# Host-side layout of weights and activations for a hybrid encoder step: transposed inputs, contiguous 512 KB weight units, norms from summed squares

### What does this kernel compute?

```python
xn  = rmsnorm(x, g_mix);  split = xn @ w_in            # 11368 columns
A   = mlstm(q, k, v, i, f)        # 8 heads of 128, chunks of 64, state C (8 x 128 x 128), n, m
B   = topk_attention(...)         # indexer picks keys, 8 query heads, 2 kv heads
mkv = rmsnorm(mem, g_mem) @ w_mem_kv                   # 256 memory tokens, 2 x 1024 columns
C   = softmax(cq @ mem_k / 16) @ mem_v                 # 4 heads of 256
h   = x + (sum_b sigmoid(G_b(xn)) * (branch_b @ w_branch[b])) @ w_out
y   = h + (silu(conv(gate)) * conv(value)) @ w_down    # [gate|value] = rmsnorm(h) @ w_up, 2 x 5632
return rmsnorm(y), keys, values, index keys, C, n, m, conv state, mem_k, mem_v
```

### What does the change do?

Numpy lays out every input as the program wants it and rearranges outputs afterwards. On the chip:
- Every weight unit is one contiguous 512 KB block, 4 KB per partition.
- `memT` and `xT` arrive channel-major; gains, conv rows, `n`, cached keys and the state C arrive turned. No turn of an input is left, nor those for the outputs `mem_k`, `k`, `kidx`. The scratch write of `xT` is gone; `hT` is read from the input.
- Square sums: ScalarE squares 4 channel tiles at a time, VectorE sums them over tiles (`square_part`, `square_sum`), and TensorE sums over channels by a product with ones (`square_sums`). The inverse root is taken on rows of 258 and 320 values, and `xn_lo` is made on VectorE (`x_lo`).
- Memory keys are multiplied in units of 4 x 128 x 256 like the values (two halves of one bank), and the order is all memory heads (32 units, k and v of head 0 alternating), then the 8 query tiles. `CHD * 5` tiles become `CHD * 4`.
- In `a_values` the product is `k_weighted x [v | 1]`, 129 columns wide, in place of the two sets of three.

```diff
-C_TILES = [(kind, h, e) for part in (("k0", "v0", "k1", "v1", "q0", "q1"), ("k2", "v2", "q2"), ("k3", "v3", "q3"))
+KV_UNITS = [(kind, 0, n) for n in range(4) for kind in "kv"] + [(kind, h, n) for h in range(1, CHD) for kind in "kv"
+                                                              for n in range(4)]
+MEM_SUM, X_SUM = 7, 19
@@ sync
+            mem_half(0, mem_first)
+            sp.dma_start(first[:, 0:4, :].rearrange("p k c -> p (k c)"), a["w_mem"][0][:, 0:4 * P]).then_inc(raw_first, 16)
+            mem_half(1, mem_in[0])
...
+            after = {1: (lambda: mem_chunk(1),), 3: (lambda: mem_chunk(2), identity), 5: (lambda: mem_chunk(3),),
+                     8: (lambda: x_chunk(0),), 9: (lambda: x_chunk(1),), 10: (lambda: x_chunk(2),), 11: (lambda: x_chunk(3),),
+                     14: (columns,), 20: (tables,)}
@@ tensor
+            pe.wait_ge(ident_in, 16)
+            for j, (kind, h, un) in enumerate(KV_UNITS):
+                if j == MEM_SUM:
+                    square_sums(0, NMEM)
+                if j == X_SUM:
+                    square_sums(1, T)
...
-                mm(M[3][:, P:2 * P], v[0], w[0], True, False)
-                mm(M[3][:, P:2 * P], v[1], w[1], False, True)
-                mm(M[3][:, 2 * P:3 * P], v[2], w[2])
-                mm(M[3][:, 384:385], w[0], K[:, C_ONE:C_ONE + 1], True, False)
-                mm(M[3][:, 384:385], w[1], K[:, C_ONE:C_ONE + 1], False, True)
-                mm(M[3][:, 385:386], w[2], K[0:TS, C_ONE:C_ONE + 1]).then_inc(a_s1, 1)
+                mm(M[3][:, 0:P + 1], w[0], v1[0], True, False)
+                mm(M[3][:, 0:P + 1], w[1], v1[1], False, True)
+                mm(M[3][:, P + 1:2 * P + 2], w[2], v1[2]).then_inc(a_s1, 1)
@@ vector
+            after = {0: (lambda: square_part(0, NMEM),), 1: (lambda: mem_los(4), lambda: mem_los(5)),
...
+                     7: (mem_inverse,), 16: (lambda: square_part(7, T), lambda: square_sum(1, T)), 18: (x_inverse,),
+                     19: (lambda: x_scaled(0), lambda: x_scaled(1)), 26: (lambda: x_lo(6),), 27: (lambda: x_lo(7),)}
+            after.update({10 + 2 * c: (lambda c=c: square_part(4 + c, T),) for c in range(3)})
+            after.update({20 + q: (lambda q=q: x_lo(q), lambda q=q: x_scaled(q + 2)) for q in range(6)})
```

More of the change, by code:

```diff
@@ L731, in _ @@
                 tile_x(pl, t, 2 * t, c0=CH if 1 <= t < 5 else 0)
-                if t < 3:
-                    (c_scores, c_probsT, c_values)[t](CHD - 1)
+                for name, h in C_SLOTS.get(2 * CHD + t, ()):
+                    stages[name](h)
                 if t == 4:
@@ new lines, in _ @@
+            after.update({9 + 2 * c: (lambda c=c: x_squares(c),) for c in range(4)})
+            after.update({19 + q: (lambda q=q: x_hi(q),) for q in range(8)})
+            stages = {"scores": c_exps, "probs": c_pT0, "values": c_his}
+            for j in range(U_CQ):
+                split(pl, j)
+                for f in after.get(j, ()):
+                    f()
+                kind, h = KV_LAST.get(j, ("", 0))
+                if kind == "v":
+                    b = pl.bank(2 * h + 1)
+                    act.wait_ge(t_inv, 1)
+                    act.wait_ge(w_used, pl.through(j))
+                    act.activation(mv[:, h, 0, :], G[b][:, 0:256], ACT.Identity, scale=mnv[:, 0:1])
+                    act.activation(mv[:, h, 1, :], G[b][:, 256:512], ACT.Identity, scale=mnv[:, 1:2]).then_inc(bank_read[b], 1)
+                    act.wait_ge(bank_read[b], pl.bank_read(2 * h + 1))
@@ L1162, in _ @@
                     act.copy(kTs[:, t - 5, PAST:SS], G[b][:, TP:T]).then_inc(bank_read[b], 1)
-                if t < 3:
-                    (c_exps, c_pT0, c_his)[t](CHD - 1)
+                for name, h in C_SLOTS.get(2 * CHD + t, ()):
+                    stages[name](h)
                 if t == 0:
@@ L1568, in _ @@
+            after.update({10 + 2 * c: (lambda c=c: square_part(4 + c, T),) for c in range(3)})
+            after.update({20 + q: (lambda q=q: x_lo(q), lambda q=q: x_scaled(q + 2)) for q in range(6)})
+            stages = {"scores": c_softmax, "probs": c_pT1, "values": c_los}
+            for j in range(U_CQ):
+                split(pl, j)
+                for f in after.get(j, ()):
+                    f()
+                kind, h = KV_LAST.get(j, ("", 0))
                 if kind == "k":
-                    dve.wait_ge(w_used, pl.through(j + 1))
+                    b = pl.bank(2 * h)
+                    dve.wait_ge(w_used, pl.through(j))
@@ L1682, in _ @@
                     swap(0, [rt[:, 0, :]], [ki2[:, :]], SWAP64)
-                if t < 3:
-                    (c_softmax, c_pT1, c_los)[t](CHD - 1)
+                for name, h in C_SLOTS.get(2 * CHD + t, ()):
+                    stages[name](h)
                 if 2 <= t < 6:
```

849 lines of the change are left out of this document (344 added, 505 removed).

### What did one profiled run look like?

One profiled execution on the slowest core, in us unless ns is written; L12 is line 12 of the kernel. 1 busy time (PEld: TensorE's weight loads), 2 busy tenths in 40 slices (PEclk: granted clock), 3 DMA queues, 4 the chain that ended last, 5 costly groups with the idle time before them and its releaser, 6 DMA issues.

```text
span 2215.9 us, 40780 instructions
## 1 busy us (share of the span) xinstructions
PE 2179.5 (98%) x14943; PEld 2154.6 (97%) x14943; DVE 1241.3 (56%) x1966; ACT 917.8 (41%) x1563; POOL 109.5 (5%) x157
## 2 busy tenths in 40 slices
PE   7799999999999999999999999999999999999998
PEld 7799999999999999999999999999999999999998
DVE  5544755455664444444445566656666566656675
ACT  5443443333343233323324444444444444444455
POOL 0301310000310000000000000000000000000000
PEclk9899999999999999999999999999999999999999
DMA  8656455554445555555565555455545555455544
GB/s 251 194 150 164 134 161 138 143 145 126 124 116 138 148 147 152 152 147 148 152 180 161 146 149 149 126 161 153 151 134 156 164 146 146 140 156 151 151 134 126
DMA packets 613173, 333.10 MB, mean 150 GB/s; under 512 B 17877, under 2 KB 608461, under 8 KB 612433
## 3 DMA queue, kind: packets, MB, share of 16 engines
q1 hardware_dynamic: 609201, 315.64, 51.3%
q0 software_dynamic: 3584, 10.81, 1.6%
q10 hardware_dynamic: 288, 5.24, 0.6%
HBM read 322.29 MB, written 9.37 MB: 150 GB/s over the span
## 4 chain that ended last, share of the span: by engine, by line
PE 95%; ACT 1%; DVE 1%; DMA 1%; issue 1%; POOL 0%; SPq 0%; ACTq 0%; DVEq 0%
PE bank L582 29%; PE bank L583 29%; PE bank L584 29%; PE bank L615 4%; PE bank L612 1%; PE bank L606 1%; PE bank L608 1%; PE bank L607 1%; PE bank L961 1%; PE bank L962 1%; PE bank L960 1%; DMA hT<-xT_scratch 0%; DVE w_lo L1430 0%; ACT w_hi L1008 0%; DMA mem_tokens<-in_mem_prompt 0%
## 5 line engine op out<-in xcount | busy, mean ns | idle before, releaser
L582 PE MATMUL bank<-xn_hi,w_hi 128*128 128x320 f32 (+1 forms) x3088 | 957.2, 310 | 2.8 <-DVE w_lo L1430 2.8
L584 PE MATMUL bank<-xn_hi,w_lo 128*128 128x320 f32 (+1 forms) x3088 | 952.5, 308 | 0.0
L583 PE MATMUL bank<-xn_lo,w_hi 128*128 128x320 f32 (+1 forms) x3088 | 952.4, 308 | 0.0
L1430 DVE TENSOR_TENSOR w_lo<-w_raw,w_hi 128x1024 fp32r<-128x1024 f32 x626 | 742.1, 1222 | 346.6 <-ACT w_hi L1008 344.9
L1008 ACT CAST w_hi<-w_raw 128x1024 fp32r<-128x1024 f32 x626 | 631.6, 1047 | 175.8 <-PE bank L584 154.7
L582 PEld LDWEIGHTS bank<-xn_hi,w_hi 128*128 128x128 f32 x3088 | 579.9, 188 | 5.5 <-DVE w_lo L1430 2.2
L583 PEld LDWEIGHTS bank<-xn_lo,w_hi 128*128 128x128 f32 x3088 | 580.0, 188 | 0.4
L584 PEld LDWEIGHTS bank<-xn_hi,w_lo 128*128 128x128 f32 x3088 | 579.9, 188 | 0.0
L583 PE MATMUL bank<-y_lo,w_hi 128*128 128x320 f32 x616 | 189.9, 308 | 0.0
L584 PE MATMUL bank<-y_hi,w_lo 128*128 128x320 f32 x616 | 189.9, 308 | 0.0
L582 PE MATMUL bank<-y_hi,w_hi 128*128 128x320 f32 x616 | 189.9, 308 | 0.0
(11 more groups left out here) (376 smaller groups left out, 2202.7 us busy)
## 6 DMA issues: line engine op xcount, KB each, us to landing
w_raw<-in_w_in SPq DMA_DIRECT2D x208, 512.0 KB, 4.2
w_raw<-in_w_up SPq DMA_DIRECT2D x176, 512.0 KB, 4.6
w_raw<-in_w_down SPq DMA_DIRECT2D x64, 512.0 KB, 4.0
w_raw<-in_w_branch SPq DMA_DIRECT2D x48, 512.0 KB, 4.0
w_raw<-in_w_mem_kv SPq DMA_DIRECT2D x32, 512.0 KB, 5.0
w_raw<-in_w_out SPq DMA_DIRECT2D x32, 512.0 KB, 4.3
w_raw<-in_w_down SPq DMA_DIRECT2D x64, 192.0 KB, 3.4
decays<-gate_scratch POOLq DMA_DIRECT2D x16, 208.0 KB, 5.3
```

The costliest lines, as they stand in the source:

```text
L582: pe.matmul(out, h, hi[:, k0 + k, c0:n], start=un == 0 and k == 0, stop=False)
L583: pe.matmul(out, h, lo[:, k0 + k, c0:n], start=False, stop=False)
L584: last = pe.matmul(out, l, hi[:, k0 + k, c0:n], start=False, stop=un == len(units) - 1 and k == nk - 1)
L1430: dve.tensor_tensor(wlo[:, pl.slot(j), :, :], raw[:, pl.slot(j), :, :], f32(whi[:, pl.slot(j), :, :]), ALU.subtract).then_inc(w_lo, 1)
```

### How long did it take before?

| | us |
|---|---|
| median of 3 runs (2218.94 to 2220.22) | 2220.09 |
| the profiled execution's own time | 2217.48 |
| its span, first to last instruction | 2215.9 |
| TensorE busy in the span | 2179.5 |
| VectorE / ScalarE / GpSimd busy | 1241.3 / 917.8 / 109.5 |

### Did it help?

Run time went down by 1.5%.

The changed kernel takes 2185.99 us (median of 4, from 2185.43 to 2187.03) against 2220.15 (4 runs, 2218.94 to 2220.34): a ratio of 0.9848, 95% interval 0.9836 to 0.986. That is 1.5% faster, 2 us above the predicted 2184 and inside the range. The profiled execution took 2185.43 us, with a span of 2183.9 us.

A forecast was written before the change was run, and what follows sets the result against it. TensorE's own work was taken to set the time. From a span of 2215.9 us, -27.1 + 0.2 - 13.6 + 1.2 + 3.0 gave 2179.6; with 1.6 outside the span and 2.6 for the median, 2184 us, range 2176 to 2192.

The forecast's parts named there:

- The likeliest case: Whole kernel: the forecast of 2184 us, 1.6% faster, own range 2180 to 2188, chance 0.62.
- 1, the start: Lead-in: constants queued behind 3.9 MB hold TensorE's first product until 13.1 us, replacing 40.15 us of lead-in: -27.1 us.
- Rival A: Start: constants land early and don't hold it, first product at 7.3 us, about 2179 us; chance 0.17.
- 2, the clock: TensorE's start: one slow stretch costing 2.5 us replaces the 2.3 us lost after the old waits: +0.2 us.
- No second fall: Sign for TensorE's clock: slow products for some 5 us from the start, then granted clock 1.0 throughout.
- 3, the work removed: TensorE outside the lead-in: turns at 0.11 us each and one-column products at 0.84 us per head go: -13.6 us.
- 4, the sums: TensorE: two added sums over channels, fp32 products of 256 and 320 columns and two of one column: +1.2 us.
- 5, the new waits: Prologue: TensorE waits for splits behind the inverse roots, 1.1 and 1.0 us in the token norm, 0.2 in memory's: +3.0 us.
- Later stages: The tail and everything after the heads: taken as unchanged, 0 us.
- Rival B: Token norm: VectorE cannot keep the pace and the start is late, 2191 us; chance 0.15.
- C: Prologue: TensorE still idles some 38 us because the norm needs all tokens, about 2219 us, no change; chance 0.02.
- D: Weight stream: 4 KB rows slower than 512-byte rows starve TensorE, 2380 us at 140 GB/s; chance 0.04.

The follow-up runs named there:

- the two kernels that let TensorE start then: Changed kernel with the constants issued second instead of behind eight transfers: 2184.76 us; or with TensorE waiting for them only at its first ones-product: 2184.86 us.
- the second profile: The changed kernel itself, unedited, measured and profiled again in the series of experiments: 2185.95 us.
- the cheaper sums: Changed kernel with VectorE's ten strided reductions of squares replaced by two contiguous additions each: 2184.7 us.
- The last experiments: Changed kernel with constants awaited at unit 7, pairwise sums, two-part token read, unit 21's split inside the token root: 2179.73 us; also unit 10's inside the memory root, scaling later: 2176.4.
- the late wait: Changed kernel with no transfer moved, TensorE waiting for the constants ahead of its first ones-product (unit 7), not its first product: 2184.86 us.
- the two steps together: On late constants wait, pairwise sums, two-part token read: unit 21's split inside the token root, 2179.73 us; then unit 10's inside the memory root, scaling one unit later, 2176.4.

### Why was the prediction right, point by point?

The likeliest case came true. The predicted span was 2179.6 us and the measured one 2183.9. The 4.3 us between them are 1.6 in the first product, 1.5 in the memory units and 1.2 behind them. The median added only 0.6 to the profiled execution and not 2.6: by luck this took 2 us off the miss, and the agreement to 2 us is better than the sum earned.

*1, the start* (-27.1): right in mechanism, too good by 1.6 us. TensorE's first row waits for `shape_consts` at 14.69 us, not 13.1. With the lower of the two rates that it weighed, 294 GB/s, its own sum would have been 16.1 (2.0 + 13.3 + 0.8). The row shows neither: between 2 and 14.7 us the DMA engines moved 343 GB/s on average, 267 up to 8 us and 411 after. Rival A saw rightly that the data are there before 8 us; the two kernels that let TensorE start then show that it would not have given 2179 but 2184.8, and for the most part not because of the transfers, which it named, but because of VectorE ahead of the memory's sum, which no part of the prediction had as the next limit at the start.

*2, the clock* (+0.2): the start cost 1.7 us of slow pace in the first profile and 2.3 in the second, for 2.5 predicted. "No second fall" was wrong for the profiled execution at 83 us, though that fall moved the first query product by only some 0.15 us, and right there for the second one, where the clock fell elsewhere (below).

*3, the work removed* (-13.6): right. 0.84 us a head by the six products, 0.11 us for each transpose put back. Of all terms it is the one worked out from rows of the same operations.

*4, the sums* (+1.2): the units behind the two sums began 0.80 and 1.02 us late, the latter with 0.31 of waiting: 1.5 us.

*5, the new waits* (+3.0): right in place and kind, with sizes off. The parts that it gives, 1.1, 1.0 and 0.2, add up to 2.3; for the 0.7 more it has no row. 1.1 and 1.0 us were predicted ahead of units 21 and 22; the second profile shows 1.77 and 0.77, and 0.7 and 0.3 ahead of units 10 and 19, 3.5 in all. Two things were left out. One is VectorE's reductions, which the prediction did not cost at all: 2.5 us each for 320 columns. With them VectorE comes to the root 2.0 us after TensorE comes to the sum (74.96 against 72.95); with the cheaper sums it is 0.75, and the wait is the 1.10 us that was predicted. The other is ScalarE at the memory's root, the 0.7 us ahead of unit 10 for which 0.2 were counted. The last experiments show that what remains with the cheaper sums comes from the order of work on VectorE and ScalarE and not from its amount.

*Later stages* (0): the prediction took them as unchanged, and 1.35 us were lost. Some 0.45 are the wait in the output projection, 1.1 us against 0.7 before, for a read that landed in 10.0 us. Some 0.9 lie in the tail, where the granted clock fell for part of the last transposes, 0.79 over 8 us:

```profile
2168.00:2176.00 8.00, 5.93 (x38) 0.79 0.22 78
```

```profile
2169.00:2177.00 8.00, 5.62 (x51) 1.00 0.23 81
```

The second row is the second profile at about the same place of the program, with the clock at 1.00. The second profile has neither that wait nor a fall here. It has a fall of its own behind the output projection, after a wait of 1.9 us that both profiles have, and needs 1.5 us more there than the first (first profile, then second):

```profile
1252.00:1256.00 4.00, 4.00 (x30) 1.00 0.74 230
```

```profile
1252.00:1256.00 4.00, 4.00 (x19) 0.57 0.71 224
```

So I put the wait and the falls down to the execution and not to the change. From the norm behind the output projection to the last down product the kernel before and the first profile of the changed one take the same time to 0.1 us.

Rival B (VectorE too slow in the token norm) was half true: VectorE kept the pace after unit 22, and lost it before, at 3 us and not 7. C and D had nothing: behind the 14.7 us at the start TensorE waits under 4 us in the prologue and not some 38, and 512-byte rows in half of the loads cost at most 1 us.

### What carries over to other kernels?

When a wait at the start is removed, count the work that the helping engine has to finish before the first point where the main engine needs a sum from it: here a start 7 us earlier gave at most 1 us until VectorE's reductions were made cheaper, and then 6 together with them. A chain on an in-order engine that is longer than the main engine's period (here a 5.6 us root against 2.88 us) can be woven with the splits it delays, and its followers put behind the split that is due next: here the two steps together gave 3 to 4 us, the first alone nothing. The engine that feeds the splits, ScalarE here, needs the same look. Work taken off the busy engine is worth the distance of starts, not the durations.

### What did the runs show of the hardware that was not expected?

At the first products the records show a granted clock of 1.00 while products of 256 columns start 0.21 us apart, the distance of the lower level; the distance of starts told the pace there and the clock record did not. From 14.7 to 18.5 us of the changed kernel:

```profile
14.70:18.50 3.80, 3.80 (x18) 3.80 (x19) 3.06 (x3) 3.07 (x5) 0.00 (x0) 1.00 1.02 407
```

Behind a wait of 1.77 us for the same unit the granted clock fell to the lower level in two of the eight profiles that have it (the first profile and the late wait) and stayed at 1.00 in the other six. With the fall some 16 products start 0.21 us apart, 1.5 us more, but the first query product came only 0.15 us later, as a wait for VectorE went in exchange. Behind the output projection, where no such wait follows, the same kind of fall cost its full 1.5 us. A VectorE reduction over a stride took 2.0 us for 128x1024 and two contiguous additions 1.1; a reciprocal of 320 fp32 columns took 2.15 us where an addition of them took 0.49.
